# The softmax rows of a first attention are normalised on ScalarE instead of VectorE

## The chip, the cores and the metric

The kernel runs on one core of one Trainium2 chip. The metric is the device time of one execution in microseconds (us). The engines that matter are TensorE (PE, with its weight loads PEld), VectorE (DVE), ScalarE (ACT) and the DMA queue that SyncE (SP) issues.

## The reference, cut to what matters

A batch of 256 tokens of width 2048 passes two transformer blocks. The first one has a latent attention of 8 heads beside a gated recurrence; for each head the scores are turned into a softmax:

```
s = (jnp.einsum('bqhd,bkhd->bhqk', qn, k_nope)
     + jnp.einsum('bqhr,bkr->bhqk', qr, k_rope))
p = jax.nn.softmax(s.astype(jnp.float32) * scale, axis=-1).astype(v.dtype)
return jnp.einsum('bhqk,bkhd->bqhd', p, v)
```

The second block has a neighbourhood attention with a bias, of the same form. Everything is float32. Around both stand large products with weights that are read once: 563 MB in all.

## The kernel before

**Weights.** Every product runs through one pipeline of chunks, 512 KB of weights each, over four slots. SP loads chunk j into `w_raw` when DVE has finished chunk j-4. ACT rounds it to `w_hi` (`round_chunk`, L1270 or L1267), DVE takes the remainder `w_lo` (`remainder`, L1742), and PE multiplies with both (L783, L780). ACT may round chunk j once PE is through with chunk j-4. The output of a panel of four chunks is moved by ACT (L1291) and DVE (L1846).

**Work beside the chunks.** Each engine executes its own program in order. That program is a walk over the chunks, and after certain chunks it calls `beside`, which puts other work there. The attention of the first block (`att1`) lies beside the 48 chunks of the phase `in_f`, which computes the recurrence's gates. It has 16 units, one for each of 8 heads and 2 halves of 128 rows. Attention step u stands behind chunk u+14 on ACT and DVE, and behind chunk u+11 on PE. Beside the same chunks DVE also accumulates a matrix-vector product for the modulation (L1812), mostly one piece of 128x1024 for each chunk, whose weights SP loads too (`mod_w`).

**One unit.** PE makes the scores (128x256, L1094 and L1095) in PSUM. DVE finds the row maximum (L2132) and multiplies it by minus the scale (L2134). ACT takes the exponential and, with it, the sum of each row (L1492). One step later DVE inverts the sum (L2140) and multiplies the row (L2142). PE transposes the unit v at step v+3 (`lag=3`, L895), when it is normalised and when ACT has copied the unit before it out of the one PSUM bank that transposes use (`moved`). ACT copies it out at its own step v+3 (L1485). PE multiplies with the values (L881), and ACT and DVE split the result in two parts (L1498, L2147). `prob1` holds four units (`depth`).

So on ACT an attention step comes between the rounding of chunk j and that of chunk j+1, and on DVE between the two remainders.

Of the kernel before, what the change touches and what calls it, by code (L numbers as in the profile page):

```python
# [21 lines left out]
ALU = mybir.AluOpType  # L22
ACT = mybir.ActivationFunctionType
# [169 lines left out]
def build(nc, d, out):  # L193
    ctx = ExitStack()
    with ctx:
# [3 lines left out]
        def place(name, shape, dt, offset=None):  # L199
            size = int(np.prod(shape[1:])) * {F32: 4, F32R: 4, I32: 4, U8: 1}[dt]  # L200
            size = -(-size // 32) * 32
            if offset is None:
                offset = at[0]
                at[0] += size
            assert offset + size <= SBUF_END, (name, offset, size)
            return nc.alloc_sbuf_tensor_at(name, shape, dt, offset=offset)
# [27 lines left out]
        small = place("small", [P, 16, 4], F32)  # L234
# [252 lines left out]
        UNITS = 2 * HEADS  # L487
# [765 lines left out]
        def _(act):  # L1253
# [224 lines left out]
            def attention_step(a, u):  # L1478
                if a.lag <= u < UNITS + a.lag:
                    v = u - a.lag  # L1480
                    h, half = divmod(v, 2)
                    act.wait_ge(*a.turned(v + 1))
                    if h >= 2:
                        act.wait_ge(*a.out(h - 1))
                    act.copy(a.prob_t[:, h % 2, :, half * P:(half + 1) * P],  # L1485
                             ps[:, 6, 0:T].rearrange("p (s q) -> p s q", s=2)).then_inc(a.moved.sem, 1)
                if u < UNITS:
                    act.wait_ge(*a.maxed(2 * u + 2))
                    if u >= a.depth:
                        act.wait_ge(*a.turned(u - a.depth + 1))  # L1490
                    src = ps[:, 4 + u % 2, 0:T] if a.bias is None else a.prob[:, u % a.depth, :]
                    act.activation(a.prob[:, u % a.depth, :], src, ACT.Exp, bias=small[:, u, 1:2],  # L1492
                                   scale=a.scale if a.bias is None else 1.0,
                                   accum_out=small[:, u, 2:3]).then_inc(a.exped.sem, 1)
                h, odd = divmod(u - a.lag - 2, 2)
                if not odd and 0 <= h < HEADS:
                    act.wait_ge(*a.out(h + 1))
                    act.copy(a.dst[:, h, 0, :], ps[:, 7, 0:T]).then_inc(a.hi.sem, 1)  # L1498

            def beside(ph, it, j, first):  # L1500
# [6 lines left out]
                if ph.name == "in_f":  # L1507
                    if j == 12:
                        move_values(att1.v_tok[:], att1.v_turned, att1.v_moved)
                    if 14 <= j < 14 + ATT_STEPS:  # L1510
                        attention_step(att1, j - 14)
                    forget_step(j)
                    if j == 36:
                        keep_rows(1)
# [17 lines left out]
                if ph.name == "in_g" and j % 3 == 2 and (j - 2) // 3 < ATT_STEPS:  # L1532
                    attention_step(att2, (j - 2) // 3)
# [192 lines left out]
        def _(dve):  # L1726
# [24 lines left out]
            def beside(ph, it, j, first):  # L1751
# [6 lines left out]
                if ph.name == "in_f":  # L1758
                    if 4 <= j < 7:
                        rope(j - 4)  # L1760
                    if 14 <= j < 14 + ATT_STEPS:
                        attention_step(att1, j - 14)
                    if j == 38:
                        take_mods(4, 5)
                        gate_gain("post_mix_g", 2)
                    forget_step(j)
# [13 lines left out]
                if ph.name == "in_g" and j % 3 == 2 and (j - 2) // 3 < ATT_STEPS:  # L1780
                    attention_step(att2, (j - 2) // 3)
# [336 lines left out]
            def attention_step(a, u):  # L2118
                if u < UNITS:
                    dve.wait_ge(*a.scores(u + 1))  # L2120
                    src = ps[:, 4 + u % 2, 0:T]
                    if a.bias is not None:
                        if u >= a.depth:
                            dve.wait_ge(*a.turned(u - a.depth + 1))
                        h, half = divmod(u, 2)
                        dve.scalar_tensor_tensor(
                            a.prob[:, u % a.depth, :], src, a.scale,
                            a.bias[:, half, h, :, :].rearrange("p i c -> p (i c)"),
                            ALU.mult, ALU.add).then_inc(a.biased.sem, 1)
                        dve.wait_ge(*a.biased(u + 1))  # L2130
                        src = a.prob[:, u % a.depth, :]
                    dve.tensor_reduce(small[:, u, 0:1], src, AX.X, ALU.max).then_inc(a.maxed.sem, 1)  # L2132
                    dve.wait_ge(*a.maxed(2 * u + 1))
                    dve.tensor_scalar(small[:, u, 1:2], small[:, u, 0:1],  # L2134
                                      -(a.scale if a.bias is None else 1.0), None,
                                      ALU.mult).then_inc(a.maxed.sem, 1)
                if 1 <= u <= UNITS:
                    v = u - 1
                    dve.wait_ge(*a.exped(v + 1))
                    dve.reciprocal(small[:, v, 3:4], small[:, v, 2:3]).then_inc(a.inverted.sem, 1)  # L2140
                    dve.wait_ge(*a.inverted(v + 1))
                    dve.tensor_scalar(a.prob[:, v % a.depth, :], a.prob[:, v % a.depth, :], small[:, v, 3:4], None,  # L2142
                                      ALU.mult).then_inc(a.normed.sem, 1)
                h, odd = divmod(u - a.lag - 2, 2)
                if not odd and 0 <= h < HEADS:
                    dve.wait_ge(*a.hi(h + 1))
                    dve.tensor_tensor(a.dst[:, h, 1, :], ps[:, 7, 0:T], a.dst[:, h, 0, :].bitcast(F32),  # L2147
                                      ALU.subtract).then_inc(a.lo.sem, 1)
# [416 lines left out]
```

## Time and profile before

| | us |
|---|---|
| median of 3 runs (lowest, highest) | 2662.97 (2662.01, 2665.58) |
| the profiled execution | 2660.91 |
| its span in the trace | 2659.0 |
| PE busy | 2578.0 (97%) |
| DVE busy | 1829.7 (69%) |
| ACT busy | 1216.9 (46%) |
| first attention, ACT's exponentials | 247.5 to 317.4 |

The spans of the trace are counted from the start of the program. The share of an engine over the whole program says little here, since the change touches 70 us of it; the stretch around them has to be read by itself. The difference between the profiled execution's time and its span is 1.9 us.

### The profile page before, as it was taken

The numbers are of one execution on the slowest core, as the hardware profiler recorded it, in microseconds if no ns is written. First come the engines' busy times: TensorE is split into PE (matmuls) and PEld (weight loads), VectorE is DVE, ScalarE is ACT, GpSimd is POOL, SyncE is SP. The second block draws the span as 40 slices with busy tenths as digits, with TensorE's granted clock in tenths as the row PEclk, the third lists the DMA queues.
The fourth block names the chain that finished last, engine by engine and source line by source line (L and its number), as shares of the span: only waits on it lengthen the run. The fifth ranks groups of instructions, "written<-read, shape, count | busy, mean of one in ns | idle before, by whom it ended". The sixth has DMA issues, their size and how long they took to land.

```text
span 2659.0 us, 39728 instructions
## 1 busy us (share of the span) xinstructions
PE 2578.0 (97%) x15041; PEld 2168.5 (82%) x15041; DVE 1829.7 (69%) x2290; ACT 1216.9 (46%) x1562; POOL 58.4 (2%) x83
## 2 busy tenths in 40 slices
PE   6899999989999999999999999999999999999998
PEld 3588777868888888888888888878788888888887
DVE  5778899888864456645648888887666555555444
ACT  4354553464434344444544444465644444444343
POOL 2100000020000000000010000000000000000000
PEclk8999999999999999999999999999999999999999
DMA  9978794858866666565565655556466555566554
GB/s 359 362 256 306 233 344 161 299 185 293 282 206 226 195 188 186 188 197 184 175 212 179 199 175 167 167 180 201 150 198 189 189 187 186 187 189 207 194 193 158
DMA packets 413756, 567.09 MB, mean 213 GB/s; under 512 B 17997, under 2 KB 302066, under 8 KB 412736
## 3 DMA queue, kind: packets, MB, share of 16 engines
q1 hardware_dynamic: 408800, 548.72, 63.2%
q0 software_dynamic: 4832, 16.68, 1.8%
q8 instruction: 83, 1.36, 0.2%
q14 instruction: 41, 0.34, 0.0%
HBM read 563.22 MB, written 2.11 MB: 213 GB/s over the span
## 4 chain that ended last, share of the span: by engine, by line
PE 48%; DVE 2%; ACT 0%; issue 0%; DVEq 0%; ACTq 0%
PE ps L783 22%; PE ps L780 11%; PE ps L802 5%; PE ps L801 5%; PE ps L800 5%; DVE w_lo L1742 1%; PE ps L881 0%; PE ps L903 0%; DVE x_tok L2009 0%; DVE tmp L1849 0%; DVE pr L1829 0%; PE ps L837 0%; DVE ring L2159 0%; ACT pr L1708 0%; DVE pr L1856 0%
## 5 line engine op out<-in xcount | busy, mean ns | idle before, releaser
L1742 DVE TENSOR_TENSOR w_lo<-w_raw,w_hi 128x1024 fp32r<-128x1024 f32 (+1 forms) x870 | 1051.9, 1214 | 670.0 <-ACT w_hi L1267 347.6
L783 PE MATMUL ps<-acts,w_hi 128*128 128x512 f32 x4096 | 1321.7, 398 | 15.9 <-DVE w_lo L1742 7.8
L780 PEld LDWEIGHTS ps<-acts,w_lo 128*128 128x128 f32 x4096 | 769.9, 188 | 169.1 <-issue 1.2
L1270 ACT CAST w_hi<-w_raw 128x1024 fp32r<-128x1024 f32 (+1 forms) x542 | 563.7, 1044 | 647.5 <-PE ps L783 567.9
L780 PE MATMUL ps<-acts,w_lo 128*128 128x256 f32 x4096 | 828.4, 278 | 0.5 <-issue 0.5
L783 PEld LDWEIGHTS ps<-acts,w_hi 128*128 128x128 f32 x4096 | 640.2, 189 | 38.1 <-issue 15.2
L1267 ACT CAST w_hi<-w_raw 128x1024 fp32r<-128x1024 f32 x328 | 339.4, 1040 | 474.1 <-PE ps L802 393.5
L800 PE MATMUL ps<-w_hi,ff 128*128 128x512 f32 x864 | 336.3, 389 | 0.0
L802 PE MATMUL ps<-w_hi,ff 128*128 128x512 f32 x864 | 336.1, 389 | 0.0
L801 PE MATMUL ps<-w_lo,ff 128*128 128x512 f32 x864 | 336.1, 389 | 0.0
L800 PEld LDWEIGHTS ps<-w_hi,ff 128*128 128x128 f32 x864 | 162.2, 188 | 34.5 <-issue 0.8
L801 PEld LDWEIGHTS ps<-w_lo,ff 128*128 128x128 f32 x864 | 162.2, 188 | 33.9
L802 PEld LDWEIGHTS ps<-w_hi,ff 128*128 128x128 f32 x864 | 162.2, 188 | 33.3
L800 PE MATMUL ps<-w_hi,acts 128*128 128x512 f32 (+1 forms) x384 | 152.8, 398 | 4.4 <-DVE w_lo L1742 2.7
L1812 DVE SCALAR_TENSOR_TENSOR mod_acc<-mod_w,silu_c,mod_acc 128x1024 f32<-128x1024 f32 x120 | 151.9, 1277 | 0.0
L801 PE MATMUL ps<-w_lo,acts 128*128 128x512 f32 (+1 forms) x384 | 149.9, 390 | 0.0
L802 PE MATMUL ps<-w_hi,acts 128*128 128x512 f32 (+1 forms) x384 | 149.8, 390 | 0.0
L1829 DVE SCALAR_TENSOR_TENSOR pr<-pr,cols (+15 forms) x240 | 113.9, 475 | 10.9 <-DVE pr L1829 6.0
L1291 ACT COPY half_sum<-ps 128x512 f32<-128x512 f32 x154 | 89.6, 582 | 39.9 <-PE ps L783 39.9
L800 PEld LDWEIGHTS ps<-w_hi,acts 128*128 128x128 f32 x384 | 74.3, 193 | 29.9 <-issue 11.9
L802 PEld LDWEIGHTS ps<-w_hi,acts 128*128 128x128 f32 x384 | 74.2, 193 | 14.4
L801 PEld LDWEIGHTS ps<-w_lo,acts 128*128 128x128 f32 x384 | 74.4, 194 | 13.6
(331 smaller groups left out, 1542.1 us busy)
## 6 DMA issues: line engine op xcount, KB each, us to landing
w_raw<-in_w_in SPq DMA_DIRECT2D x216, 512.0 KB, 3.9
w_raw<-in_w_down SPq DMA_DIRECT2D x216, 512.0 KB, 4.5
w_raw<-in_w_gate_up SPq DMA_DIRECT2D x176, 512.0 KB, 3.6
mod_w<-in_w_mod SPq DMA_DIRECT2D x160, 512.0 KB, 6.3
w_raw<-in_w_up SPq DMA_DIRECT2D x128, 512.0 KB, 4.2
w_raw<-in_w_out SPq DMA_DIRECT2D x64, 512.0 KB, 4.7
mod_more<-in_w_mod SPq DMA_DIRECT2D x32, 512.0 KB, 12.0
w_raw<-in_w_in POOLq DMA_DIRECT2D x16, 512.0 KB, 7.2
```

The costliest lines, as they stand in the source:

```text
L780: mm = pe.matmul(ps[:, bank, 0:T], w_lo[:, slot, k, c:c + P], lin_.act[:, kk, 0, :], start=False, stop=at_last and n == 0, skip_group_chec ...
L783: mm = pe.matmul(ps[:, bank, :], w_hi[:, slot, k, c:c + P], lin_.act[:, kk, :, :], start=at_first, stop=at_last and n == 1, skip_group_che ...
L800: pe.matmul(o, a_hi, hi, start=at_first, stop=False, skip_group_check=True)
L801: pe.matmul(o, a_hi, lo, start=False, stop=False, skip_group_check=True)
L802: mm = pe.matmul(o, a_lo, hi, start=False, stop=at_last, skip_group_check=True)
L1267: act.copy(wide[1][:, slot, 0:kn, 0:lin_.width], wide[0][:, slot, 0:kn, 0:lin_.width]).then_inc(hi_ready, 1)
L1270: act.copy(w_hi[:, slot, 0:kn, 0:lin_.width], w_raw[:, slot, 0:kn, 0:lin_.width]).then_inc(hi_ready, 1)
L1291: act.copy(half_sum[:, pair, 0:n, :], ps[:, 2 * pair:2 * pair + n, T:2 * T]).then_inc(half_ready, 1)
L1742: dve.tensor_tensor(low[cut], raw[cut], high[cut].bitcast(F32), ALU.subtract).then_inc(lo_ready, 1)
L1812: ins = dve.scalar_tensor_tensor(acc, mod_w[:, slot, :], c, acc, ALU.mult, ALU.add)
L1829: ins = dve.scalar_tensor_tensor(o, z_, w, o, ALU.mult, ALU.add)
```

## The change

The multiplication of a row by its inverse sum moves from DVE to ACT in the first attention. The second attention, which has a bias, keeps it on DVE. On ACT it stands in step u behind the exponential of unit u and handles unit v = u-1. It waits for DVE's inversion of v. In step 16, which has no exponential, it stands alone.

```diff
@@ ACT, attention_step
                     act.activation(a.prob[:, u % a.depth, :], src, ACT.Exp, bias=small[:, u, 1:2],
                                    scale=a.scale if a.bias is None else 1.0,
                                    accum_out=small[:, u, 2:3]).then_inc(a.exped.sem, 1)
+                if a.bias is None and 1 <= u <= UNITS:
+                    v = u - 1
+                    act.wait_ge(*a.inverted(v + 1))
+                    row = a.prob[:, v % a.depth, :]
+                    act.activation(row, row, ACT.Identity, scale=small[:, v, 3:4]).then_inc(a.normed.sem, 1)
@@ DVE, attention_step
                     dve.reciprocal(small[:, v, 3:4], small[:, v, 2:3]).then_inc(a.inverted.sem, 1)
-                    dve.wait_ge(*a.inverted(v + 1))
-                    dve.tensor_scalar(a.prob[:, v % a.depth, :], a.prob[:, v % a.depth, :], small[:, v, 3:4], None,
-                                      ALU.mult).then_inc(a.normed.sem, 1)
+                    if a.bias is not None:
+                        dve.wait_ge(*a.inverted(v + 1))
+                        dve.tensor_scalar(a.prob[:, v % a.depth, :], a.prob[:, v % a.depth, :], small[:, v, 3:4], None,
+                                          ALU.mult).then_inc(a.normed.sem, 1)
```

On ACT, these rows stand before in the last steps of the attention, from the exponential of unit 15 on (`prob_104` is `prob1`; lines of before):

```order
L1492 ACTIVATE prob_104,small<-ps,small 128x256
L1498 CAST att_out<-ps 128x256
L1270 CAST w_hi<-w_raw 128x1024
L1485 COPY prob_t<-ps 128x2x128
L1270 CAST w_hi<-w_raw 128x1024
L1485 COPY prob_t<-ps 128x2x128
L1498 CAST att_out<-ps 128x256
```

In the changed kernel the same place reads:

```order
L1492 ACTIVATE prob_104,small<-ps,small 128x256
L1499 ACTIVATE prob_104<-prob_104,small 128x256
L1503 CAST att_out<-ps 128x256
L1270 CAST w_hi<-w_raw 128x1024
L1485 COPY prob_t<-ps 128x2x128
L1499 ACTIVATE prob_104<-prob_104,small 128x256
L1270 CAST w_hi<-w_raw 128x1024
L1485 COPY prob_t<-ps 128x2x128
L1503 CAST att_out<-ps 128x256
```

The new row L1499 stands ahead of the rounding of the next chunk, behind each of the exponentials 1 to 15 and once more, in step 16, with no exponential ahead of it. No row that loads a function table was added.

On DVE, the end of step 15 and step 16 of before:

```order
L2132 TENSOR_REDUCE small<-ps 128x1
L2134 TENSOR_SCALAR small<-small 128x1
L2140 RECIPROCAL small<-small 128x1
L2142 TENSOR_SCALAR prob_104<-prob_104,small 128x256
L2147 TENSOR_TENSOR att_out<-ps,att_out 128x256
L2301 TENSOR_TENSOR lb<-cols 128x8 x2
L1742 TENSOR_TENSOR w_lo<-w_raw,w_hi 128x1024
L1812 SCALAR_TENSOR_TENSOR mod_acc<-mod_w,silu_c,mod_acc 128x1024
L2140 RECIPROCAL small<-small 128x1
L2142 TENSOR_SCALAR prob_104<-prob_104,small 128x256
L1742 TENSOR_TENSOR w_lo<-w_raw,w_hi 128x1024
```

And of the changed kernel:

```order
L2137 TENSOR_REDUCE small<-ps 128x1
L2139 TENSOR_SCALAR small<-small 128x1
L2145 RECIPROCAL small<-small 128x1
L2153 TENSOR_TENSOR att_out<-ps,att_out 128x256
L2307 TENSOR_TENSOR lb<-cols 128x8 x2
L1747 TENSOR_TENSOR w_lo<-w_raw,w_hi 128x1024
L1817 SCALAR_TENSOR_TENSOR mod_acc<-mod_w,silu_c,mod_acc 128x1024
L2145 RECIPROCAL small<-small 128x1
L1747 TENSOR_TENSOR w_lo<-w_raw,w_hi 128x1024
```

Only the multiplication is gone; the inversion stays where it was, behind the chunk's remainder and the piece of modulation. PE's order is the same in both kernels.

## Rows read from the trace of the kernel before

**Rows 1.** Busy time in stretches, with times each engine ran; then PEclk, DMA share, GB/s.

```profile
310.00:320.00 10.00, 7.70 (x43) 6.42 (x44) 7.95 (x16) 4.53 (x11) 0.00 (x0) 1.00 0.66 218
320.00:330.00 10.00, 10.00 (x58) 8.74 (x57) 9.96 (x13) 7.81 (x13) 0.00 (x0) 1.00 0.71 237
...
360.00:370.00 10.00, 7.80 (x42) 6.30 (x42) 10.00 (x10) 3.64 (x4) 0.00 (x0) 1.00 1.05 379
```

**Rows 2.** Waits in 240 to 345: us in total, times, longest.

```profile
ACT prob L1492 <- DVE small L2134: 42.3, 16, 3.0
DVE w_lo L1742 <- ACT w_hi L1270: 14.2, 18, 1.6
...
PE ps L895 <- ACT prob_t L1485: 3.4, 4, 1.6
```

**Rows 3.** Instructions of L1492: ns min/median/max, first and last start.

```profile
L1492 ACT ACTIVATE prob<-ps,small x16: 474/476/479, 247.5 to 317.4; 128x256 f32<-128x256 f32 x16
...
L1492 ACT ACT_TABLE_LOAD  x2: 1283/1283/1283, 244.4 to 1530.5; - x2
```

**Rows 4.** Timeline of ACT: start us, us, line, what, idle before it.

```profile
313.35 1.04 ACT L1270 CAST w_hi<-w_raw 128x1024 fp32r<-128x1024 f32 x1
...
317.40 0.48 ACT L1492 ACTIVATE prob<-ps,small 128x256 f32<-128x256 f32 x1 [2.74 <-DVE small L2134]
...
317.86 0.36 ACT L1498 CAST att_out<-ps 128x256 fp32r<-128x256 f32 x1
318.11 1.05 ACT L1270 CAST w_hi<-w_raw 128x1024 fp32r<-128x1024 f32 x1
319.06 0.38 ACT L1485 COPY prob_t<-ps 128x256 f32<-128x256 f32 x1
319.32 1.07 ACT L1270 CAST w_hi<-w_raw 128x1024 fp32r<-128x1024 f32 x1
```

**Rows 5.** Timeline of DVE over the same steps.

```profile
314.42 1.23 DVE L1742 TENSOR_TENSOR w_lo<-w_raw,w_hi 128x1024 fp32r<-128x1024 f32 x1 [1.11 <-ACT w_hi L1270]
315.56 1.28 DVE L1812 SCALAR_TENSOR_TENSOR mod_acc<-mod_w,silu_c,mod_acc 128x1024 f32<-128x1024 f32 x1
316.76 0.42 DVE L2132 TENSOR_REDUCE small<-ps 128x1 f32<-128x256 f32 x1
317.21 0.15 DVE L2134 TENSOR_SCALAR small<-small 128x1 f32<-128x1 f32 x1
317.28 0.15 DVE L2140 RECIPROCAL small<-small 128x1 f32<-128x1 f32 x1
...
321.54 0.15 DVE L2140 RECIPROCAL small<-small 128x1 f32<-128x1 f32 x1
321.73 0.35 DVE L2142 TENSOR_SCALAR prob<-prob,small 128x256 f32<-128x256 f32 x1
322.00 1.22 DVE L1742 TENSOR_TENSOR w_lo<-w_raw,w_hi 128x1024 fp32r<-128x1024 f32 x1
```

**Rows 6.** Timeline of PE: the last wait of a transpose (unit 14).

```profile
319.59 0.41 PE L895 MATMUL ps<-consts,prob 128*128 128x128 f32 x2 [1.58 <-ACT prob_t L1485]
```

**Rows 7.** Timeline of ACT in a later stage: four ACTIVATEs and what follows.

```profile
1761.87 1.71 ACT L1546 ACTIVATE pr<-pr,cols 128x256 f32<-128x256 f32 x4
1763.48 1.04 ACT L1270 CAST w_hi<-w_raw 128x1024 fp32r<-128x1024 f32 x1
```

**Rows 8.** Instructions of L1619, an Identity with scale and bias columns.

```profile
L1619 ACT ACTIVATE hf<-hf,lb x8: 585/588/603, 331.8 to 336.2; 128x256 f32<-128x256 f32 x8
```

**Rows 9.** Waits in 325 to 450.

```profile
DVE w_lo L1742 <- ACT w_hi L1270: 3.0, 4, 1.7
```

**Rows 10.** Timeline of PE: the last wait for a remainder in this phase.

```profile
372.86 0.50 PE L783 MATMUL ps<-acts,w_hi 128*128 128x512 f32 x1 [1.40 <-DVE w_lo L1742]
```

**Rows 11.** Waits of the DMA queue of SP in 240 to 400.

```profile
SPq L663 <- DVE w_lo L1742: 71.0, 26, 8.3
```

## The prediction

> **What bounds the kernel now.** I read the stretches first, then the waits, then the timelines of the engines beside each other. Over the program PE is busy 97% of the time, so any time that PE stands still in the attention is time of the kernel. The stretch from 310 to 320 shows PE at 7.70 of 10 us, DVE at 7.95 and ACT at 4.53 [rows 1]: nobody is full. That is the mark of a ring of waits, and the waits name it: ACT's exponential waits for DVE's negated maximum 16 times, 42.3 us in all, and DVE's remainder waits for ACT's rounding 18 times, 14.2 us in all [rows 2]. Both engines wait for each other, in turn, in every step.
>
> The timelines give the ring piece by piece. DVE: remainder at 314.42, modulation at 315.56, maximum at 316.76, negated maximum at 317.21 [rows 5]. ACT: the exponential at 317.40, the copy of the attention's output at 317.86, the rounding of the next chunk at 318.11 [rows 4]. The rounding that starts at 313.35 releases the remainder at 314.42, 1.07 us later [rows 4, 5], and so on round. Sixteen exponentials stand from 247.5 to 317.4 [rows 3], so a turn takes 69.9/15 = 4.66 us on average. PE is only a little faster than the ring: it runs into it four times, 3.4 us in all, at the transpose that needs ACT's copy of the unit before [rows 2]. The last of these waits is at unit 14: ACT copies unit 13 from 319.06 and PE goes on at 319.59, after 1.58 us idle [rows 4, 6]. At that point PE is at the ring's heels, so whatever delays the ring's last turns delays PE by as much.
>
> After the ring the picture is another one. From 320 to 330 DVE is busy 9.96 of 10 us and from 360 to 370 10.00 of 10 [rows 1]; between 325 and 450 it waits for ACT's rounding only 4 times, 3.0 us in all [rows 9]. PE catches up with it and waits for remainders, the last time at 372.86 [rows 10]. So from 322 to there DVE's chain sets PE's pace.
>
> **What the change removes.** DVE loses 16 multiplications of 0.35 us; one runs from its start at 321.73 to the next start at 322.00, so it is worth 0.27 us of DVE's issue time [rows 5]. Inside the ring that is worth nothing: behind the multiplication DVE waits for the rounding, 1.11 us in the step shown [rows 5], and the multiplication stood in that same gap. The gap grows, the ring stays. If the gap were not there, all sixteen would give 16 x 0.27 = 4.3 us of DVE time.
>
> **What it adds.** ACT gains 16 Identity instructions of 128x256 from SBUF to SBUF with a column as scale. Fifteen of them, in steps 1 to 15, stand behind the exponential and ahead of the rounding, so inside the ring. The trace has none with a scale column alone on this shape in a row of starts, but it has the nearest: one with one column (a bias), four of which start at 1761.87 with the next instruction at 1763.48: 1.61/4 = 0.40 us from start to start; the last of the four starts 3 x 0.40 in and ends at 1.71, so one lasts 0.50 us and overlaps the next by 0.10 [rows 7]. An Identity with two columns lasts 0.588 us; less the same overlap that is 0.49, the upper end [rows 8]. The lower end is the cheapest thing of that shape on ACT, the copy from PSUM at 317.86 with the next start at 318.11: 0.25 us [rows 4]. I take 0.40, since the number of columns and the source are those of the new instruction. So 15 x 0.40 = 6.0 us (bounds 3.8 and 7.4).
>
> Does the new instruction wait for the inversion? In steps 1 to 15 DVE's inversion starts at 317.28 and lasts 0.15 us, so it ends at 317.43, while ACT is free for the next instruction at 317.86 [rows 4, 5]. No; there are 0.43 us in hand. The transpose of unit 0 doesn't wait either, it comes a turn or more after the multiplication.
>
> **The sixteenth one.** Step 16 has no exponential, and before, ACT ran through it: rounding at 318.11, copy at 319.06, next rounding at 319.32, that is 2.2 us ahead of DVE's inversion of unit 15 at 321.54 [rows 4, 5]. Now ACT has to wait there for that inversion, and queued behind the waiting instruction are the rounding of chunk 31, the copy of unit 14, the output and the next panel's half. So the ring turns once more. Without the shift of 6.0 us the inversion ends at 321.69, ACT starts 0.04 later (as 317.21 + 0.15 to 317.40), the Identity takes 0.40, and the remainder starts 1.07 behind the rounding: 321.69 + 0.04 + 0.40 + 1.07 = 323.20 instead of 322.00 [rows 4, 5]. That is 1.2 us more, in which the saved 0.27 is already counted. The bounds of the Identity make it 1.05 to 1.3. DVE's chain from 322 on starts 7.2 us late, and ends so: its four gaps after that hang on ACT, whose work is shifted by the same, and PE meets it again by 372.86 [rows 9, 10]. PE alone would be only 6.0 us late at unit 14; it takes over the rest when it waits for remainders.
>
> **The sum.** 6.0 + 1.2 = 7.2 us (bounds 3.8 + 1.05 = 4.9 and 7.4 + 1.3 = 8.7). On the profiled execution's 2660.91 us that makes 2668.1; that execution is 2.1 us under the median of the runs shown, so the median should go from 2662.97 to 2670.2.
>
> **A rule beside it.** The table "Rules for kernel authors" of the Trainium skill's page "ScalarE: Activation LUTs" says to do multiplications on VectorE and not on ScalarE; the rows agree in size, since the multiplication costs DVE 0.27 us a piece and the nearest thing on ACT 0.40 us [rows 5, 7]. Going by that difference alone one would sum 16 x 0.13 = 2.1 us of loss. Going by the place of the work, the 0.27 was free and the 0.40 is not, and that is why the sum above is 7.2.
>
> **Rivals.** *DVE was the bound, and is relieved.* DVE is busy 7.95 of 10 us and ACT 4.53 [rows 1]. If DVE's load and not the ring held up PE, the 4.3 us taken from it would cover PE's whole wait of 3.4 us [rows 2], and the time would be 2662.97 - 3.4 = 2659.6, not slower. It decides if DVE starts remainders with no wait; against it stand the 18 waits for the rounding [rows 2]. The Trainium skill's page "Perfetto Trace Analysis", section "Optimizing Scalar/DVE Operations", says that offloading from a saturated DVE to Scalar may make sense, which is this rival's rule; the trace shows a DVE that waits in these steps. Chance 0.05.
>
> *The delay is given back in the stage behind.* From 360 to 370 the DMA engines are full (share 1.05 at 379 GB/s), while during the ring their share is 0.66 [rows 1]. If the queue used the added 7.2 us to fetch ahead, the full stage would be shorter by as much and the time would stay at 2663. Against it: SP's loads wait for DVE's remainders 26 times, 71.0 us in all [rows 11]; with four slots it can't fetch ahead, so all issues move with the ring. Only the added turn's 1.2 us may vanish in part, which gives 2669.0 and belongs to the forecast. Chance of a return of 2 us or more (2663 to 2668): 0.12.
>
> *The Identity costs more than itself.* If it needed its own function table, two loads of 1.28 us in each of 15 steps [rows 3] would add some 38 us, 2709. The order of the changed program has no further load, so chance 0.01. If the inversion arrives over 0.43 us later than now, every turn gains a wait; a price of 0.49 and a wait of 0.2 in each of 15 turns would be 10.4 + 1.3 = 11.7 us, 2674.7. Chance 0.07.
>
> **How the numbers follow.** The forecast has 0.75, and its own range is 2667 to 2673: the bounds 2662.97 + 4.9 = 2667.9 and 2662.97 + 8.7 = 2671.7, and about 1 us on either side for the spread of the runs (2662.01 to 2665.58). The range of 2666 to 2673.5 adds the upper part of the returned delay and leaves the rest of the rivals out. About 0.2% (5.3 us) is what a measurement of this kernel can tell from no change. Slower by more: 0.75 x 0.95 + 0.08 = 0.79, and with a little of the rival that gives back, 0.80. Faster by more would need 5.3 us, which not even the relieved DVE gives; 0.03 for what I don't see. Within: 0.17.
>
> **What would show it.** In the changed trace 16 instructions at the new line of some 0.50 us; the exponentials from 247.5 to about 323.4 instead of 317.4; DVE's wait for the rounding grown from 14.2 us by 15 x (0.40 + 0.27) + 1.1 to about 25 us; PE's wait at the transposes grown from 3.4 to about 9.4 us; the remainder of 322.00 at about 329.2; and PE's last wait for a remainder near 380. The prediction is wrong if the exponentials keep their pace of 4.66 us, if the remainder behind step 16 isn't later than the rest of the ring, or if PE's last wait for a remainder in this phase comes less than 5 us later than now.

## The result, and the profile after

The changed kernel is slower: 2671.01 us at the median of 7 runs (2665.05 to 2673.45) against 2662.01 (2660.88 to 2665.58), a ratio of 1.0029 with a 95% interval of 1.0019 to 1.0038, so 5 to 10 us. The forecast was 2670.2 with a range of 2666.0 to 2673.5; its sum of 7.2 us stands against 9.0 us between these medians. The profiled execution took 2667.13 us with a span of 2665.2, against 2660.91 and 2659.0.

The waits of the changed kernel between 240 and 352 us (total, times, longest) answer to [rows 2]:

```profile
ACT prob L1492 <- DVE small L2139: 42.5, 16, 3.0
DVE w_lo L1747 <- ACT w_hi L1270: 22.1, 19, 1.9
...
PE ps L895 <- ACT prob_t L1485: 7.6, 7, 2.0
DVE att_out L2153 <- ACT att_out L1503: 7.3, 6, 1.2
...
ACT prob L1499 <- DVE small L2145: 2.3, 1, 2.3
```

The ring is the same one: ACT still waits 16 times for the negated maximum. DVE's wait for the rounding grew by 7.9 us, PE's at the transposes from 3.4 to 7.6 us, and there is one new wait, of 2.3 us, of the Identity for the inversion.

The instructions of the two ACT lines in the changed kernel (ns min/median/max, first and last start):

```profile
L1499 ACT ACTIVATE prob<-prob,small x16: 495/498/510, 251.9 to 327.2; 128x256 f32<-128x256 f32 x16
```
```profile
L1492 ACT ACTIVATE prob<-ps,small x16: 474/476/477, 246.9 to 322.4; 128x256 f32<-128x256 f32 x16
```

The first and last exponential stand 75.5 us apart instead of 69.9. The difference of 5.6 us is 14 x 0.40, since only the Identities of steps 1 to 14 lie between them; the fifteenth comes behind the last exponential.

ACT's timeline over steps 15 and 16 answers to [rows 4], DVE's and PE's to [rows 5, 6, 10]:

```profile
322.44 0.48 ACT L1492 ACTIVATE prob<-ps,small 128x256 f32<-128x256 f32 x1 [2.74 <-DVE small L2139]
...
322.91 0.49 ACT L1499 ACTIVATE prob<-prob,small 128x256 f32<-128x256 f32 x1
323.31 0.36 ACT L1503 CAST att_out<-ps 128x256 fp32r<-128x256 f32 x1
323.56 1.05 ACT L1270 CAST w_hi<-w_raw 128x1024 fp32r<-128x1024 f32 x1
324.51 0.38 ACT L1485 COPY prob_t<-ps 128x256 f32<-128x256 f32 x1
327.17 0.51 ACT L1499 ACTIVATE prob<-prob,small 128x256 f32<-128x256 f32 x1 [2.29 <-DVE small L2145]
327.59 1.03 ACT L1270 CAST w_hi<-w_raw 128x1024 fp32r<-128x1024 f32 x1
```
```profile
326.98 0.15 DVE L2145 RECIPROCAL small<-small 128x1 f32<-128x1 f32 x1
328.65 1.23 DVE L1747 TENSOR_TENSOR w_lo<-w_raw,w_hi 128x1024 fp32r<-128x1024 f32 x1 [1.51 <-ACT w_hi L1270]
```
```profile
325.03 0.41 PE L895 MATMUL ps<-consts,prob 128*128 128x128 f32 x2 [1.96 <-ACT prob_t L1485]
...
379.52 0.50 PE L783 MATMUL ps<-acts,w_hi 128*128 128x512 f32 x1 [1.39 <-DVE w_lo L1747]
```

The Identity starts at 322.91 and what follows it at 323.31: 0.40 us. In step 16 the Identity stands 2.29 us, and the rounding behind it, which began 1.21 us after the rounding before it, now begins 4.03 us after it. Counted from the first exponential, since this execution came there 0.57 us earlier, the remainder of chunk 31 is at 328.65 - 246.92 = 81.73 instead of 322.00 - 247.49 = 74.51, so 7.2 us later. PE's last wait for a remainder is at 379.52 - 246.92 = 132.60 instead of 125.37 us, again 7.2.

### The profile page after: what moved, and what is told of

Same layout as the page of the kernel before. It is cut to its first block, busy times and chain, and to the rows that moved or that the text cites. A ratio compares the mean times of both kernels' runs of the same rounds, so it can differ in the third digit from the quotient of the medians.

```text
span 2665.2 us, 39728 instructions
## 1 busy us (share of the span) xinstructions
PE 2585.2 (97%) x15041; PEld 2169.8 (81%) x15041; DVE 1824.7 (68%) x2274; ACT 1224.6 (46%) x1578; POOL 58.6 (2%) x83
## 4 chain that ended last, share of the span: by engine, by line
PE 48%; DVE 2%; ACT 0%; issue 0%; DVEq 0%; ACTq 0%
PE ps L783 22%; PE ps L780 11%; PE ps L802 5%; PE ps L801 5%; PE ps L800 5%; DVE w_lo L1747 1%; PE ps L881 0%; PE ps L903 0%; DVE x_tok L2014 0%; DVE tmp L1854 0%; DVE pr L1834 0%; PE ps L837 0%; DVE ring L2165 0%; ACT pr L1713 0%; DVE pr L1861 0%
## 5 line engine op out<-in xcount | busy, mean ns | idle before, releaser
L780 PEld LDWEIGHTS ps<-acts,w_lo 128*128 128x128 f32 x4096 | 771.4, 188 | 170.0 <-issue 1.3
L780 PE MATMUL ps<-acts,w_lo 128*128 128x256 f32 x4096 | 829.5, 279 | 0.6 <-issue 0.6
L802 PEld LDWEIGHTS ps<-w_hi,acts 128*128 128x128 f32 x384 | 73.6, 192 | 14.2
L801 PEld LDWEIGHTS ps<-w_lo,acts 128*128 128x128 f32 x384 | 73.8, 192 | 13.4
```

The source lines that it names most:

```text
L780: mm = pe.matmul(ps[:, bank, 0:T], w_lo[:, slot, k, c:c + P], lin_.act[:, kk, 0, :], start=False, stop=at_last and n == 0, skip_group_chec ...
L801: pe.matmul(o, a_hi, lo, start=False, stop=False, skip_group_check=True)
L802: mm = pe.matmul(o, a_lo, hi, start=False, stop=at_last, skip_group_check=True)
```

## A measure that is finer than the time

The times of one kernel spread by 5 to 11 us between executions, which is as much as the effects. Much of that spread, told further down, arises behind the stage that the change touches, so stretches of the trace are the better measure. Three are used. The first goes from the first to the last exponential. The second goes from the first transpose of the values (L872), ahead of the attention, to the first matmul of the recurrence's diagonal blocks (L1105), behind the stage full of DMA. The third ends there too, but begins at DVE's first negated maximum (L2134, L2139 in the changed kernel), the last thing ahead of the first exponential; up to there the order is the same in all ten kernels. The ends for the kernel before and the changed one:

```profile
238.44 1.91 PE L872 MATMUL ps<-consts,kv 128*128 128x128 f32 x16
247.30 0.15 DVE L2134 TENSOR_SCALAR small<-small 128x1 f32<-128x1 f32 x1
391.47 1.29 PE L1105 MATMUL ps<-hq,qb 128*32 128x32 f32 x128
```
```profile
237.88 1.91 PE L872 MATMUL ps<-consts,kv 128*128 128x128 f32 x16
246.73 0.15 DVE L2139 TENSOR_SCALAR small<-small 128x1 f32<-128x1 f32 x1
398.11 1.30 PE L1105 MATMUL ps<-hq,qb 128*32 128x32 f32 x128
```

That is 153.03 us before and 160.23 after from the transposes on, and 144.17 and 151.38 from the negated maximum on: 7.2 more either way. All runs, in us:

| kernel | exponentials | transposes to diagonal (against before) | first maximum to diagonal (against before) | ratio of the times (95%) |
|---|---|---|---|---|
| before | 69.9 | 153.03 | 144.17 | |
| changed | 75.5 | 160.23 (+7.20) | 151.38 (+7.21) | 1.0029 (1.0019 to 1.0038) |
| c_after, the same again | 75.5 | 160.15 (+7.12) | 150.97 (+6.80) | 1.0022 (1.0011 to 1.0032) |
| e_gap | 69.9 | 152.19 (-0.84) | 143.20 (-0.97) | 0.9994 (0.9984 to 1.0003) |
| e_last | 75.5 | 158.71 (+5.68) | 149.62 (+5.45) | 1.0025 (1.0016 to 1.0034) |
| e_removed | 69.9 | 153.63 (+0.60) | 144.18 (+0.01) | 1.0004 (0.9995 to 1.0013) |
| e_added | 75.6 | 160.77 (+7.74) | 151.56 (+7.39) | 1.0016 (1.0007 to 1.0025) |
| e_double | 81.1 | 167.27 (+14.24) | 157.54 (+13.37) | 1.0054 (1.0040 to 1.0068) |
| n_cut | 64.1 | 147.69 (-5.34) | 138.52 (-5.65) | 0.9980 (0.9970 to 0.9991) |
| n_cut_act | 64.7 | 148.16 (-4.87) | 139.22 (-4.95) | 0.9978 (0.9969 to 0.9987) |

The stretches are from one trace each. From the transposes to the first negated maximum, where no edit reaches, the ten traces have 8.85 to 9.73 us, so the second stretch holds up to 0.9 us that has nothing to do with the edits; the third leaves that out. The two traces of the changed kernel agree to 0.1 us in the second stretch and to 0.4 in the third. A difference of less than about 1 us between two of these stretches is therefore not told from nothing; the exponentials and the remainder of chunk 31, counted from the first exponential, repeat to 0.1 us in these two traces.

## The experiments

Two theories stood against each other. By the ring, the Identity costs since it stands between ACT's exponential and its rounding, and DVE's multiplication was worth nothing since it stood in a wait. By the rival, it is the load of the engines that counts: 16 more instructions on ACT, 16 fewer on DVE.

**c_after: the changed kernel again.** No edit.

> The changed kernel again, as a control beside the next three. Ring theory: 7 us slower than before (ratio about 1.0027), exponentials from first to last 75.5 us apart (69.9 before), and 16 Identity instructions whose starts add 0.40 us to each turn. Rival (work on ScalarE is dear wherever it stands): the same time, so this run alone tells nothing between them.

The time was 2669.07 us at the median of 8 against 2663.72 of 30, ratio 1.0022. The ring's turns repeat, and the remainder of chunk 31 is 81.71 us behind the first exponential (81.73 in the first trace).

**e_gap: the Identity in ACT's wait.** The call behind the exponential is taken out and this one put ahead of it:

```diff
+                if a.bias is None and 2 <= u <= UNITS + 1:
+                    v = u - 2
+                    act.wait_ge(*a.inverted(v + 1))
+                    row = a.prob[:, v % a.depth, :]
+                    act.activation(row, row, ACT.Identity, scale=small[:, v, 3:4]).then_inc(a.normed.sem, 1)
                 if u < UNITS:
                     act.wait_ge(*a.maxed(2 * u + 2))
```

> Same 16 Identity instructions on ScalarE, but each one step later and ahead of its exponential, in the 2.7 us in which ScalarE waits for the negated maximum; the multiplication is gone from VectorE as in the change. Ring theory: the turn goes back to 4.66 us, the exponentials span 69.9 us, step 16 has no wait for the inversion, and the time is that of before within 0.5 us (ratio 1.000, that is 7 us under the changed kernel). Rival theory (16 more instructions of 0.40 us on ScalarE cost 6.4 us wherever they stand): as slow as the changed kernel. Third (VectorE was the bound and its relief is worth something once the ring is as before): 3 to 4 us faster than before.

One step of ACT's timeline:

```profile
302.37 1.04 ACT L1270 CAST w_hi<-w_raw 128x1024 fp32r<-128x1024 f32 x1
303.30 0.37 ACT L1485 COPY prob_t<-ps 128x256 f32<-128x256 f32 x1
303.56 0.52 ACT L1491 ACTIVATE prob<-prob,small 128x256 f32<-128x256 f32 x1
306.42 0.48 ACT L1497 ACTIVATE prob<-ps,small 128x256 f32<-128x256 f32 x1 [2.34 <-DVE small L2139]
```

The wait for the negated maximum shrank from 2.74 to 2.34 us and took the Identity in whole; the ring turns as before. The time is that of before, and 1.0029 became 0.9994. The load theory is out: the same 16 instructions on the same engine cost 7 us in one place and nothing in another. Of the third theory, a gain of 3 to 4 us from DVE's relief, the times alone don't dispose: the interval of the ratio reaches down to 0.9984, which is 4.3 us. The trace speaks against it, with 1.0 us. Even that is hardly the relief: e_removed relieves DVE by as much, and its remainders come at the same moments as those of e_gap, within 0.05 us, up to chunk 40. There e_removed waits twice for the rounding, 0.98 us in all, which e_gap doesn't, and its stretch ends with a gain of nothing.

**e_last: only the last Identity moved**, to step 17.

```diff
-                if a.bias is None and 1 <= u <= UNITS:
-                    v = u - 1
+                if a.bias is None and (1 <= u < UNITS or u == UNITS + 1):
+                    v = min(u - 1, UNITS - 1)
```

> The changed kernel with only its last Identity (unit 15) moved from step 16 to step 17, behind the rounding of chunk 31 and the copy of unit 14. Ring theory with a further turn at step 16: 1.2 us under the changed kernel, the remainder of chunk 31 at most 5.6 us plus 0.3 later than before against the start of the first exponential, VectorE's wait of 1.5 us ahead of it gone. Rival (the sixteenth costs nothing, since PE meets neither ScalarE nor VectorE there): no change in PE's last wait for a remainder of this phase against the changed kernel.

DVE's timeline of steps 16 and 17:

```profile
325.20 0.16 DVE L2145 RECIPROCAL small<-small 128x1 f32<-128x1 f32 x1
325.28 1.20 DVE L1747 TENSOR_TENSOR w_lo<-w_raw,w_hi 128x1024 fp32r<-128x1024 f32 x1
```

The remainder of chunk 31 starts right behind the inversion; the 1.51 us of waiting are gone. Counted from the first exponential it comes at 80.09 us (325.28 - 245.19) instead of 81.73, so 1.6 us sooner: the 1.2 of the added turn, and 0.38 of the multiplication, since the remainder follows the inversion's start after 0.08 us here and after 0.46 in the kernel before [rows 5]. It is worth something only here, where DVE doesn't wait. The stretches are 1.5 and 1.8 us shorter than with the change. The medians (2668.71 and 2669.07 us, ratios 1.0025 and 1.0022) can't tell 1.5 us; the traces carry this verdict alone.

**e_removed: the removal alone.** The rows of the first attention stay unnormalised, so this kernel leaves out a part of the function; the transposes wait for the inversion.

```diff
...
-                    dve.reciprocal(small[:, v, 3:4], small[:, v, 2:3]).then_inc(a.inverted.sem, 1)
+                    inv = dve.reciprocal(small[:, v, 3:4], small[:, v, 2:3])
+                    inv.then_inc(a.inverted.sem if a.bias is not None else a.normed.sem, 1)
...
```

> The removal alone: neither engine multiplies the rows of the first attention, so its softmax is left unnormalised; transposes wait for the inversion. Ring theory: VectorE's multiplication stood in its wait for the rounding, so the time is that of before, at most 0.3 us less (step 16), and VectorE's wait for the rounding grows by about 4 us. Rival (VectorE was the bound): 3 us or more faster than before.

The waits between 240 and 345 us:

```profile
ACT prob L1492 <- DVE small L2134: 42.3, 16, 3.0
DVE w_lo L1742 <- ACT w_hi L1270: 17.8, 20, 1.6
```

The time stayed (2664.26 us against 2663.72), and DVE's wait for the rounding grew by 3.6 us. Another 2.3 us went to its wait for ACT's half of the output, which grew from 2.6 to 4.9 us. Together that is 5.9 us, between 15 and 16 times the 0.38 us that e_last shows for one multiplication. The remainder of chunk 31 comes 0.37 us sooner than before (74.14 against 74.51), but PE's last wait for a remainder is where it was, at 125.41 us against 125.37, and the third stretch is the same to 0.01 us.

**e_added: the addition alone**, on the kernel before, into a row that nobody reads.

```diff
                                    accum_out=small[:, u, 2:3]).then_inc(a.exped.sem, 1)
+                if a.bias is None and 1 <= u < UNITS:
+                    act.activation(spare_row[:, :], consts[:, 0:T], ACT.Identity, scale=consts[:, 0:1])
```

> The addition alone: the kernel before, VectorE still multiplying, with 15 further Identity instructions of 128x256 on ScalarE (a constant tile into a row that nobody reads), one behind each of the exponentials 1 to 15. They wait for nothing. Ring theory: each turn 0.40 us longer, exponentials 75.5 us from first to last, 6.0 us slower than before (ratio 1.0023). If the multiplication's leaving VectorE had helped the change, this one would be slower than the changed kernel rather than 1.2 us faster.

The exponentials span 75.6 us and the remainder of chunk 31 is 6.0 us late against the first exponential (327.75 - 247.2 against 74.5), as expected. But the second stretch grew by 7.7 us, 1.7 more than expected. Of these, 0.35 us lie ahead of the first negated maximum. For most of the rest the trace shows where it arises. After its wait of 1.96 us at unit 14, PE ran at half its clock for about 3 us; these are the stretches of this kernel, with PEclk third from the end:

```profile
323.00:325.00 2.00, 0.38 (x3) 0.06 (x1) 0.80 (x5) 2.00 (x6) 0.00 (x0) 1.00 1.09 391
325.00:327.00 2.00, 1.66 (x7) 1.43 (x7) 2.00 (x2) 1.42 (x3) 0.00 (x0) 0.67 0.25 100
327.00:329.00 2.00, 2.00 (x7) 1.62 (x7) 1.96 (x5) 1.56 (x3) 0.00 (x0) 0.50 0.24 37
```

The transpose of unit 15 came 5.52 us after that of unit 14 (4.00 in c_after, where the clock held), and ACT stood 2.02 us for it:

```profile
331.27 0.37 ACT L1486 COPY prob_t<-ps 128x256 f32<-128x256 f32 x1 [2.02 <-PE ps L896]
331.67 1.28 ACT L1609 ACT_TABLE_LOAD   x1
...
333.18 1.04 ACT L1271 CAST w_hi<-w_raw 128x1024 fp32r<-128x1024 f32 x1
```

Queued behind are a table load and the rounding of chunk 33, and DVE's remainder waited 0.82 us for that. PE's last wait for a remainder is then 7.1 us late. So e_added's stretch is the 6.0 of the ring, 1.1 behind a fall of the clock and 0.6 of the differences that one trace has from another; how often the clock falls there the one trace doesn't say. The ratio of the times, 1.0016, holds 6.0 us in its interval.

**e_double: two Identities in a turn**, the same lines on the changed kernel.

> The changed kernel with the same 15 idle Identity instructions on top, so two of them in each turn. Ring theory: linear, 12.0 + 1.2 = 13.2 us slower than before (ratio 1.0050), exponentials 81.1 us from first to last. Rival (a part of the delay is given back in the full stage behind): clearly less than twice the change's loss.

Exponentials 81.1 us, again 14 x 0.40 more; the remainder of chunk 31 comes 13.2 us late (335.13 - 247.38 = 87.75 against 74.51), just the 12.0 + 1.2 expected, and at the diagonal blocks the delay is 13.4 us. The second stretch has 14.2 only because 0.9 us were lost ahead of the attention. The times are 14.2 us apart (2677.56 against 2663.36), with 10.7 to 18.1 in the interval. The stage full of DMA gave nothing back.

**n_cut: the ring cut**, on the kernel before. ACT takes the exponential of the unit before, behind the next rounding.

```diff
-                if u < UNITS:
-                    act.wait_ge(*a.maxed(2 * u + 2))
+                e = u - 1 if a.bias is None else u
+                if 0 <= e < UNITS:
+                    act.wait_ge(*a.maxed(2 * e + 2))
...
```

> The kernel before with the ring cut: in the first attention ScalarE takes the exponential of unit u-1 in step u, behind the rounding of the next chunk, instead of unit u ahead of it; VectorE still multiplies. Ring theory: rounding no longer waits for the negated maximum, so the pace is PE's, its 3.4 us of waits at the transposes vanish, and the time is 3 to 5 us under before. Rival (the stage behind, full of DMA, takes it back): same as before.

**n_cut_act: the ring cut and the multiplication on ACT**, as in e_gap, ahead of that exponential.

> The ring cut as in the kernel beside it, and the multiplication on ScalarE, for unit u-2 ahead of the exponential of unit u-1. With no ring, the engine that multiplies shouldn't matter: the same as with the ring cut and VectorE multiplying, within 1 us. If VectorE's load bounds it once the ring is gone, faster than that by up to 4 us; if ScalarE's does, slower.

The waits of n_cut and of n_cut_act in 240 to 345 (n_cut) and 240 to 340:

```profile
ACT prob_t L1485 <- PE ps L895: 33.6, 16, 3.6
DVE w_lo L1743 <- ACT w_hi L1270: 8.8, 20, 1.7
```
```profile
ACT prob_t L1485 <- PE ps L895: 29.1, 16, 3.6
DVE w_lo L1748 <- ACT w_hi L1270: 11.6, 18, 1.7
...
ACT prob L1491 <- DVE small L2146: 0.5, 1, 0.5
```

ACT no longer waits for the maximum, but for 0.3 us once in n_cut; it waits for PE, and PE has no wait at a transpose left. From 248.24 to 320.00 the profile of n_cut shows PE busy for 71.76 of 71.76 us, so the stage is bound by PE. Both kernels are faster than before: 2659.3 us (ratio 0.9980) and 2657.3 (0.9978) against 2663.36. Between them the stretches show 0.5 and 0.7 us, less than they can tell, and the intervals overlap: with the ring gone no run shows a difference between the engines that multiply.

## Why the prediction was right, step by step

- *The ring.* Shown. What stands on it costs its whole time (e_added, e_double) and what stands in its waits costs nothing (e_gap, e_removed). Cut, it frees about 5 us (n_cut).
- *0.40 us for an Identity, 15 times, 6.0 us.* The Identity's start to the next start is 0.40 us, and the remainder of chunk 31 in e_added 6.0 us late. The list of what the trace would show had one slip: it put the last exponential 6.0 us late, where the sum's own count leaves 14 Identities and 5.6 us.
- *The sixteenth, 1.2 us.* Measured 1.2 at the remainder of chunk 31 (7.2 against 6.0), and 1.6 in e_last with the multiplication's 0.38. Where it came back into PE's path, at the waits of 379.52, is as forecast.
- *The removal is worth nothing.* Shown by e_removed, 0.01 us in the third stretch. The price of a multiplication was put too low, at 0.27 us: the 0.11 us between inversion and multiplication go with it, which makes 0.38. Since it stands in a wait, the sum is not touched.
- *Nothing is given back behind.* Shown by e_double. Both other rivals, too: DVE was no bound, and the price of the Identity held.
- *The size of PE's wait.* Forecast 9.4 us, measured 7.6 by the same row. The delay itself is there: from the first negated maximum to the transpose of unit 14 are 72.29 us before and 78.30 after, 6.0 more. PE's idle time took 4.2 of them, and the other 1.8 stand in the profile as busy time of as many matmuls (383 and 382). The step mis-sized is that the growth of 6.0 us would all be in the one row.
- *DVE's wait for the rounding*, forecast about 25 us, was 22.1. In the steps with an output DVE waits for ACT's half of it first, and both the freed time and the Identity's went there: that wait grew from 2.6 to 7.3 us. The two rows grew by 12.6 us together, against 11.1 forecast for the one; with 0.38 in place of 0.27 the forecast would have been 12.8.
- *The median within 1 us* is luck in part. What the traces bear out is the 7.2 us; the medians give 9.0 us here and 5.4 in c_after, and the forecast lies between them.

## What to carry to other kernels

Before moving work from a busy engine to an idle one, look at what stands on either side of it in the order of the engine that takes it. Two engines that wait for each other in every step form a ring; its length is the sum of the pieces between the waits, whatever their shares of busy time are, and a piece may go for nothing into the wait just ahead of the event that closes the ring. An order that lets one engine start its next piece before it waits cuts the ring; here the question which engine does the work then had no price that the runs can tell.

Also look at the last turn of a loop that is shifted by a step: where an engine used to run through it, it may now have to wait for a value that comes at the other's own pace, with everything queued behind.

## What the runs showed of the hardware that was not expected

**Stops of PE at fixed places of its program make much of the spread between executions.** In the recurrence's level steps, in the 60 us behind the stretches, one of the two kinds of level matmul starts first and last here (c_after, then before):

```profile
L1146 PE MATMUL ps<-hq,kf x640: 176/183/236, 404.9 to 449.9; 128*32 128x16 f32 x160
```
```profile
L1146 PE MATMUL ps<-hq,kf x640: 176/183/204, 399.7 to 440.5; 128*32 128x16 f32 x160
```

That is 45.0 us against 40.8. Of the ten traces, five have 40.2 to 40.8 us there (before, changed, e_gap, e_double, n_cut_act) and five 44.4 to 45.0 (c_after, e_last, e_removed, e_added, n_cut). PE's timeline of c_after, with the stops that are put down to nothing the profile shows ("issue"):

```profile
430.35 0.95 PE L1146 MATMUL ps<-qb,kb 128*32 128x16 f32 x90 [0.83 <-issue]
435.45 1.09 PE L1146 MATMUL ps<-hq,kf 128*32 128x16 f32 x106 [0.84 <-issue]
440.27 1.22 PE L1146 MATMUL ps<-qb,kb 128*32 128x16 f32 x122 [0.57 <-issue]
...
445.20 0.50 PE L780 MATMUL ps<-acts,w_lo 128*128 128x256 f32 x2 [2.58 <-issue]
```

The same instruction in the kernel before, and in n_cut:

```profile
435.86 0.39 PE L780 MATMUL ps<-acts,w_lo 128*128 128x256 f32 x2 [0.49 <-issue]
```
```profile
435.03 0.40 PE L780 MATMUL ps<-acts,w_lo 128*128 128x256 f32 x2 [2.03 <-issue]
```

These stops within the 128 level matmuls of a step come with 90, 106 and 122 of them still to go, so 16 earlier from step to step. From one such stop to the next, the one at L780 among them, the ten traces have 127 to 130 matmuls and as many weight loads or, where stops between are missing, a multiple of 128 of each, to within 2 (255 to 257, 383 to 385, 512, 767, 895). So the places lie 256 of PE's instructions apart. Wherever a trace has one, it is at the same place of the program; some are missing in one trace or another, and their lengths differ. At the L780 shown the five short traces stop for no more than 0.59 us and the five long ones for 1.76 to 2.79; the stops within the level matmuls add to 2.5 to 3.8 us in the short ones and 4.5 to 6.5 in the long ones. It follows the execution and not the change: the changed kernel is among the short ones in one of its traces and among the long ones in the other, and their spans, 2665.2 and 2669.0 us, differ by 3.8.
**TensorE's clock falls behind some stand-stills of 2 us and not behind others.** In c_after it fell behind that stop of 2.58 us:

```profile
444.00:446.00 2.00, 0.80 (x4) 0.70 (x4) 2.00 (x2) 0.00 (x0) 0.00 (x0) 0.84 0.62 177
446.00:448.00 2.00, 2.00 (x8) 1.71 (x7) 1.61 (x3) 0.00 (x0) 0.00 (x0) 0.50 0.26 93
```

From the stop's end to the next level matmul are then 3.42 us (445.20 to 448.62), where n_cut, which ran on at 1.00 behind its 2.03 us, needed 1.95 (435.03 to 436.98): 1.5 us for the fall. It is a part of the draw and not its cause, since n_cut has the 4 us without it. The clock fell in the same stage in four of the five long traces, in or right behind stops of 2.58 us (c_after), 2.79 (e_last), 2.30 (e_removed) and 1.71 (e_added), and in none of the short ones. In the profiled execution of the changed kernel the clock fell earlier, to 0.50 (1.2 GHz) behind PE's wait of 1.96 us at unit 14; columns as in [rows 1]:

```profile
323.00:325.00 2.00, 0.07 (x1) 0.00 (x0) 0.93 (x4) 1.89 (x5) 0.00 (x0) 1.00 1.02 364
325.00:327.00 2.00, 1.97 (x9) 1.74 (x10) 2.00 (x3) 0.00 (x0) 0.00 (x0) 0.73 0.12 49
327.00:329.00 2.00, 2.00 (x8) 1.71 (x8) 0.49 (x3) 1.83 (x4) 0.00 (x0) 0.50 0.40 80
329.00:331.00 2.00, 2.00 (x13) 1.70 (x12) 2.00 (x3) 1.67 (x4) 0.00 (x0) 0.91 1.00 376
```

It cost 1.5 us between the transposes of units 14 and 15 (325.03 to 330.51, against 323.99 to 327.99 in c_after, whose wait was 1.95 us and whose clock stayed at 1.00). There this was hidden, since PE meets DVE's later chain afterwards: counted from the first exponential, DVE's remainders come at the same moments with and without it, within 0.02 us, from chunk 31 (81.73 and 81.71) to chunk 38 (105.70 and 105.68). What lets the clock fall behind one stand-still and not behind another stays open; the length alone doesn't decide, since e_double stood 2.35 us at the transpose of unit 14 and its clock stayed at 1.00.
